# Products of a 64-row block in the two column halves of the TensorE array

### What is the reference?

```python
def layer_inputs(x, norm_g, w_in, b_gate, qn_g, kn_g):
    h = rmsnorm(x, norm_g) @ w_in          # D_MODEL = 1024
    qa, ka, va, za, qb, kb, vb, zb, ga, gb = jnp.split(h, _split_points(), axis=-1)   # 8 x 512, 2 x 1024
    qa = rmsnorm(qa.reshape(B, T, H_A, 2, DK_A), qn_g)
    ka = rmsnorm(ka.reshape(B, T, H_A, 2, DK_A), kn_g)
    ...

def layer_output(x, oa, ob, za, zb, ga, gb, subln_g, lam_init, w_oa, w_ob, w_out):
    oa = (rmsnorm(oa, subln_g) * (1.0 - lam_init)).reshape(B, T, W_A) * jax.nn.silu(za)
    ob = rmsnorm(ob).reshape(B, T, W_B) * jax.nn.silu(zb)
    m = ga * (oa @ w_oa) + gb * (ob @ w_ob)
    return x + m @ w_out
```

### What was edited?

For block 0 each product is written in two pieces of 256 columns. The first piece goes to partitions 0 to 63 of the bank and the second to partitions 64 to 127, both in the bank's columns 0 to 255. The same 64 stationary columns are loaded for each piece. Every reader of such a bank takes two instructions of 256 columns where it took one of 512, and its semaphore rises with the second. Blocks 1 to 16 keep their instructions. Below is the diff; the readers in `rv`, `rk` and `proj` for v are split as in `gate_tanh` and left out.

```diff
@@ -625,6 +625,12 @@
     v_s = dout("v_s", [NS, 512])
     r_s = dout("r_s", [4, 128, 128])
 
+    def pieces(b, bank):
+
+        if b:
+            return [(bank[:, 0:512], slice(0, 512))]
+        return [(bank[0:NS, 0:256], slice(0, 256)), (bank[NS:128, 0:256], slice(256, 512))]
+
     def rows(whole, own, b):
         return own if b == 0 else whole[(b - 1) * 128:b * 128, :]
 
...
@@ -797,8 +803,8 @@
         def mm_tm(bk, b, Wt):
             c0, nt = blk_info(b)
             for kc_ in range(8):
-                ins = e.matmul(banks[bk][0:nt, :], lhsT=XNT[:, kc_, c0:c0 + nt], rhs=Wt[:, kc_, :],
-                               start=(kc_ == 0), stop=(kc_ == 7))
+                for dst, cols in pieces(b, banks[bk]):
+                    ins = e.matmul(dst, lhsT=XNT[:, kc_, c0:c0 + nt], rhs=Wt[:, kc_, cols], start=(kc_ == 0), stop=(kc_ == 7))
             return ins
 
         def gain():
...
@@ -825,8 +831,8 @@
             for part in parts:
                 need("w", what, part)
                 for c in range(4 * part, 4 * part + 4):
-                    ins = e.matmul(banks[bk][0:nt, :], lhsT=XNT[:, c, c0:c0 + nt], rhs=Wt[:, c, :], start=(c == 0),
-                                   stop=(c == 7))
+                    for dst, cols in pieces(b, banks[bk]):
+                        ins = e.matmul(dst, lhsT=XNT[:, c, c0:c0 + nt], rhs=Wt[:, c, cols], start=(c == 0), stop=(c == 7))
             return ins
 
         def begin(b, what, bk):
...
@@ -1091,8 +1097,9 @@
                 take(2 * pair + half, "y", b, half)
                 need("w", "out", half)
                 for c in range(8):
-                    ins = e.matmul(banks[2 * pair + half][0:nt, :], lhsT=mT[:, c, c0:c0 + nt],
-                                   rhs=Wout[half][:, c, :], start=(c == 0), stop=(c == 7))
+                    for dst, cols in pieces(b, banks[2 * pair + half]):
+                        ins = e.matmul(dst, lhsT=mT[:, c, c0:c0 + nt], rhs=Wout[half][:, c, cols], start=(c == 0),
+                                       stop=(c == 7))
                 ins.then_inc(up("y_mm", "y_mm", b, half), 1)
 
         do = {"gain": gain, "xtr": xtr, "begin": begin, "proj": proj, "qtr": qtr, "ktr": ktr, "scores": scores, "values": values, "ct": ct, "za": za, "rq": rq,
...
@@ -1211,8 +1221,9 @@
             e.wait_ge(*at(mm, b))
             if (what, b) in tanh_before:
                 e.wait_ge(*at(*tanh_before[(what, b)]))
-            e.activation(out=tanh[0:nt, :], in_=banks[bk][0:nt, :], func=AF.Tanh, scale=0.5
-                         ).then_inc(up("tanh", what + "_th", b), 1)
+            for src, cols in pieces(b, banks[bk]):
+                ins = e.activation(out=tanh[0:nt, cols], in_=src, func=AF.Tanh, scale=0.5)
+            ins.then_inc(up("tanh", what + "_th", b), 1)
 
         def za(b, bk):
             gate_tanh("za", "za_mm", b, bk)
...
@@ -1343,18 +1356,18 @@
             nt = blk_info(b)[1]
             e.wait_ge(*at("rs8", b, what))
             for one in what:
-                scale = rs8[0:nt, b % 4, root_cols[one]].unsqueeze(2).to_broadcast([nt, 8, 64])
-                src = banks[bq if one == "q" else bkk][0:nt, :].rearrange("p (g d) -> p g d", g=8)
-                if one == "q":
-                    if b >= 3:
-                        e.wait_ge(*at("q_tr", b - 3))
-                    e.tensor_tensor(out=qnb[b % 3][0:nt, :].rearrange("p (g d) -> p g d", g=8), in0=src, in1=scale,
-                                    op=ALU.mult).then_inc(up("qn", "qn", b), 1)
-                else:
-                    if b >= 2:
-                        e.wait_ge(*at("kob", b - 2))
-                    e.tensor_tensor(out=knf[b % 2][0:nt, :].rearrange("p (g d) -> p g d", g=8), in0=src, in1=scale, op=ALU.mult
-                                    ).then_inc(up("knf", "knf", b), 1)
+                if one == "q" and b >= 3:
+                    e.wait_ge(*at("q_tr", b - 3))
+                if one == "k" and b >= 2:
+                    e.wait_ge(*at("kob", b - 2))
+                dst = qnb[b % 3] if one == "q" else knf[b % 2]
+                for src, cols in pieces(b, banks[bq if one == "q" else bkk]):
+                    n = src.shape[1] // 64
+                    g0 = root_cols[one].start + cols.start // 64
+                    scale = rs8[0:nt, b % 4, g0:g0 + n].unsqueeze(2).to_broadcast([nt, n, 64])
+                    ins = e.tensor_tensor(out=dst[0:nt, cols].rearrange("p (g d) -> p g d", d=64),
+                                          in0=src.rearrange("p (g d) -> p g d", d=64), in1=scale, op=ALU.mult)
+                ins.then_inc(up("qn", "qn", b) if one == "q" else up("knf", "knf", b), 1)
 
         def qtr(b):
             nt = blk_info(b)[1]
...
@@ -1380,8 +1393,10 @@
             c0, nt = blk_info(b)
             e.wait_ge(*at(*th))
             if b == 0:
-                return e.scalar_tensor_tensor(out=own[0:nt, :], in0=tanh[0:nt, :], scalar=1.0, in1=banks[bk][0:nt, :],
-                                              op0=ALU.add, op1=ALU.mult)
+                for src, cols in pieces(b, banks[bk]):
+                    ins = e.scalar_tensor_tensor(out=own[0:nt, cols], in0=tanh[0:nt, cols], scalar=1.0, in1=src, op0=ALU.add,
+                                                 op1=ALU.mult)
+                return ins
             return e.scalar_tensor_tensor(out=out[:, :, c0:c0 + 128], in0=tanh.rearrange("p (h d) -> p h d", h=4),
                                           scalar=1.0, in1=banks[bk].rearrange("p (h d) -> p h d", h=4), op0=ALU.add,
                                           op1=ALU.mult)
...
@@ -1596,9 +1614,10 @@
                 if n >= 2:
                     e.wait_ge(*at("y_out", out_order[n - 2], half))
                 e.wait_ge(*at("y_mm", b, half))
-                e.scalar_tensor_tensor(out=yb[(2 * n + half) % 4][0:nt, :], in0=banks[2 * pair + half][0:nt, :], scalar=0.5,
-                                       in1=xres[res_slot(n)][0:nt, half, :], op0=ALU.mult, op1=ALU.add
-                                       ).then_inc(up("y", "y", b, half), 1)
+                for src, cols in pieces(b, banks[2 * pair + half]):
+                    ins = e.scalar_tensor_tensor(out=yb[(2 * n + half) % 4][0:nt, cols], in0=src, scalar=0.5,
+                                                 in1=xres[res_slot(n)][0:nt, half, cols], op0=ALU.mult, op1=ALU.add)
+                ins.then_inc(up("y", "y", b, half), 1)
 
         do = {"gain": gain, "norm": norm, "xtr": xtr, "proj": proj, "roots": roots, "qtr": qtr, "za": za, "rz": rz, "rk": rk, "rt": rt, "rs": rs,
               "ru": ru, "ro": ro, "rb": rb, "ct": ct, "finish": finish, "squares": squares_of, "sf": sf, "gated_a": gated_a,
```

More of the change, by code:

```diff
@@ L1150, in proj @@
                     e.wait_ge(*at("V", b - 2))
-                e.activation(out=vfb[b % 2][0:nt, :], in_=banks[bk][0:nt, :], func=AF.Copy
-                             ).then_inc(up("vfb", "vfb", b), 1)
+                for src, cols in pieces(b, banks[bk]):
+                    ins = e.activation(out=vfb[b % 2][0:nt, cols], in_=src, func=AF.Copy)
+                ins.then_inc(up("vfb", "vfb", b), 1)
                 return
@@ L1158, in proj @@
                 e.wait_ge(*at("ss8", *sq_order[n - 2]))
-            e.activation(out=sq[n % 2][0:nt, :], in_=banks[bk][0:nt, :], func=AF.Square).then_inc(up("sq", "sq", b, what), 1)
+            for src, cols in pieces(b, banks[bk]):
+                ins = e.activation(out=sq[n % 2][0:nt, cols], in_=src, func=AF.Square)
+            ins.then_inc(up("sq", "sq", b, what), 1)
         def roots(b, what, bq, bkk):
@@ L1237, in rv @@
                 e.wait_ge(*at("ro_mm", b - 1))
-            e.activation(out=vb[0:nt, :], in_=banks[bk][0:nt, :], func=AF.Copy).then_inc(up("vb", "vb", b), 1)
+            for src, cols in pieces(b, banks[bk]):
+                ins = e.activation(out=vb[0:nt, cols], in_=src, func=AF.Copy)
+            ins.then_inc(up("vb", "vb", b), 1)
         def ro(b, bk):
@@ L1406, in rk @@
                 e.wait_ge(*at("ru_mm", b - 1))
[L1407 to L1410, removed]
+            for src, cols in pieces(b, banks[bk]):
+                n = src.shape[1] // 128
+                h0 = cols.start // 128
+                ins = e.tensor_tensor(out=khat[0:nt, cols].rearrange("p (h d) -> p h d", d=128),
+                                      in0=src.rearrange("p (h d) -> p h d", d=128),
+                                      in1=zeta[0:nt, h0:h0 + n].unsqueeze(2).to_broadcast([nt, n, 128]), op=ALU.mult)
+            ins.then_inc(up("khat", "khat", b), 1)
         def rt(b, bk):
```

### What does the profiler show before the change?

The page is one execution under the profiler, slowest core; times in us unless marked ns, Lnnn a source line. Parts: engine busy times, 40 slices in busy tenths (PEclk is TensorE's granted clock), DMA queues, the critical chain, the costliest instruction groups (busy, mean ns, idle before and its releaser), DMA issues.

```text
span 728.7 us, 16904 instructions; the slowest of 8 cores (726.2 to 728.7 us)
## 1 busy us (share of the span) xinstructions
PE 679.3 (93%) x5370; PEld 387.3 (53%) x5370; DVE 351.6 (48%) x978; ACT 375.7 (52%) x732; POOL 221.8 (30%) x585
## 2 busy tenths in 40 slices
PE   3989999899999998999999899999999999999997
PEld 1344555356565655656565565654444545666643
DVE  2585777334646364555745665563232224222243
ACT  3375765577667677666767776662422201333300
POOL 2064444604243241232412333254222201222210
PEclk9999999999999999999999999999999999999999
DMA  8946996695040440404130300039900069600033
GB/s 171 179 129 186 249 247 145 128 166 63 3 59 3 59 54 7 60 2 59 21 40 1 67 2 3 1 49 163 203 6 1 0 189 275 187 1 1 1 115 131
DMA packets 40776, 62.48 MB, mean 86 GB/s; under 512 B 19121, under 2 KB 21297, under 8 KB 39922
## 3 DMA queue, kind: packets, MB, share of 16 engines
q0 software_dynamic: 23136, 25.33, 24.8%
q1 hardware_dynamic: 17554, 36.08, 15.4%
HBM read 68.77 MB, written 17.83 MB: 119 GB/s over the span
## 4 chain that ended last, share of the span: by engine, by line
PE 79%; ACT 6%; DVE 6%; issue 5%; DMA 2%; POOL 1%; DVEq 0%; ACTq 0%; POOLq 0%
PE psall L800 14%; PE psall L828 12%; PE psall L1094 8%; PE psall L1062 8%; PE psall L1068 8%; PE psall L1083 8%; PE psall L931 7%; PE psall L891 5%; PE psall L970 3%; ACT TMP L1194 2%; DMA WB<-w_in 2%; PE psall L873 1%; PE psall L817 1%; ACT TMP L1214 1%; PE psall L956 1%
## 5 line engine op out<-in xcount | busy, mean ns | idle before, releaser
L1194 ACT ACTIVATE TMP<-psall,consts 128x768 bf16<-128x768 f32 (+2 forms) x204 | 160.0, 829 | 34.5 <-PE psall L873 19.1
L1586 DVE SCALAR_TENSOR_TENSOR TMP<-TMP,psall 128x512 f32<-128x512 f32 (+2 forms) x80 | 47.4, 595 | 114.5 <-PE psall L1083 55.8
L828 PE MATMUL psall<-WA,XNT 128*128 128x512 bf16 (+1 forms) x408 | 97.3, 393 | 3.8 <-DVE XNT L1329 3.7
L800 PE MATMUL psall<-WB,XNT 128*128 128x512 bf16 (+1 forms) x408 | 96.4, 379 | 4.0 <-DVE TMP L1426 1.6
L1792 POOL TENSOR_TENSOR KVQ<-TMP 128x512 bf16<-128x512 f32 (+2 forms) x40 | 43.1, 1078 | 148.1 <-DVE TMP L1586 148.1
L931 PE MATMUL psall<-KVQ,TMP 128*128 128x129 bf16 x1088 | 85.5, 222 | 2.9 <-DVE TMP L1535 1.6
L1263 ACT ACTIVATE TMP<-psall,consts 128x512 f32<-128x512 f32 (+2 forms) x40 | 24.5, 613 | 106.0 <-PE psall L1062 75.2
L931 PEld LDWEIGHTS psall<-KVQ,TMP 128*128 128x128 bf16 x1088 | 66.1, 98 | 23.6 <-issue 19.0
L828 PEld LDWEIGHTS psall<-WA,XNT 128*128 128x128 bf16 (+1 forms) x408 | 39.8, 101 | 50.9 <-issue 11.2
L891 PE MATMUL psall<-KVQ 64*128 64x384 bf16 (+2 forms) x408 | 54.0, 312 | 8.1 <-ACT TMP L1194 5.7
L800 PEld LDWEIGHTS psall<-WB,XNT 128*128 128x128 bf16 (+1 forms) x408 | 37.7, 98 | 42.3 <-issue 5.9
(11 more groups left out here) (167 smaller groups left out, 1094.3 us busy)
## 6 DMA issues: line engine op xcount, KB each, us to landing
OAB<-x_p SPq DMA_DIRECT2D x15, 512.0 KB, 8.1
y_p<-KVQ SPq DMA_DIRECT2D x24, 256.0 KB, 2.7
KVQ<-x_p SPq DMA_DIRECT2D x9, 512.0 KB, 6.6
k_p<-TMP SPq DMA_DIRECT2D x16, 256.0 KB, 3.0
v_p<-TMP SPq DMA_DIRECT2D x16, 256.0 KB, 4.6
WB<-w_in POOLq DMA_DIRECT2D x16, 256.0 KB, 7.3
WA<-ck POOLq DMA_DIRECT2D x8, 512.0 KB, 7.1
WA<-cv POOLq DMA_DIRECT2D x8, 512.0 KB, 10.0
```

The costliest lines, as they stand in the source:

```text
L800: ins = e.matmul(banks[bk][0:nt, :], lhsT=XNT[:, kc_, c0:c0 + nt], rhs=Wt[:, kc_, :], start=(kc_ == 0), stop=(kc_ == 7))
L828: ins = e.matmul(banks[bk][0:nt, :], lhsT=XNT[:, c, c0:c0 + nt], rhs=Wt[:, c, :], start=(c == 0), stop=(c == 7))
L1194: ins = e.activation(out=p[:, 0:768].rearrange("p (c n) -> p c n", c=2)[:, :, c0:nq], in_=two[:, :, c0:nq], func=AF.Exp, bias=btab[:, col: ...
L1586: e.scalar_tensor_tensor(out=u[i][:, 0:n], in0=th[i][:, 0:n], scalar=1.0, in1=banks[4 * half + 2 + m][:, 0:n], op0=ALU.add, op1=ALU.mult). ...
```

### How long did it take before?

| what | value |
|---|---|
| time, median of 3 runs | 735.13 us (733.84 to 736.94) |
| profiled execution, its slowest core's span | 728.7 us (cores 726.2 to 728.7) |
| granted TensorE clock, all cores | 0.993 to 0.998 |
| busy: TensorE, its weight loads | 679.3 us (93%), 387.3 us (53%) |
| busy: ScalarE, VectorE, GpSimd | 375.7, 351.6, 221.8 us |
| chain that ended last | PE 79%, ACT 6%, DVE 6%, issue 5%, DMA 2% |

### What happened to the run time?

Run time went down by 0.5%.

| | before | after |
|---|---|---|
| time, median of 7 runs each | 735.38 us | 731.26 us |
| ratio, with 95% interval | | 0.995 (0.9927 to 0.9973) |
| profiled execution: slowest core's span (all cores) | 728.7 us (726.2 to 728.7) | 732.6 us (724.7 to 732.6) |
| TensorE busy | 679.3 us | 673.9 us |

The change makes the kernel faster by 3.7 us (0.5% of 735), with an interval of 2.0 to 5.4 us. The profiled execution after happens to have a slow core: its span is longer than before's although the median time is shorter. Stages are, and as medians of the eight cores. In some executions the cores of one die ran at a lower granted clock (0.82 in one of the kernel before, which took 837.7 us); all ratios and means leave these out.

A forecast was written before the change was run, and what follows sets the result against it. TensorE, busy for 93% of the span, was taken to bound the kernel nearly everywhere. Savings of 1.7 (output), 2.8 (middle) and 1.5 us (projections), less 0.3 and 0.3, were netted at 5.4 us: 729.7 us, range 726.5 to 735.5.

The forecast's parts named there:

- this step: Block 0's nine products: a pair of 256-column matmuls side by side takes about half of the old 512-column matmul.
- its two conditions: Block 0's matmuls: pairs overlap, as row halves did; doubled weight loads, 0.06 us apart, fit into a pair's 0.11 us.
- The output term: Output product at the very end: saves 1.7 us, all on the path, gives back about 0.3 us for VectorE's last addition.
- The middle term: Block 0's products in the middle: saves up to 3.8 us, of which 2.8 counted, since TensorE also waits there.
- The projection term: Block 0's q, k, v: 8.9 us shrink by up to 4.4, 1.5 counted; elsewhere ScalarE, VectorE and weight arrival set the pace.
- The strongest way to the other side: Block 0's pairs: column halves take turns; 0.8 us of second starts and 0.2 us per nine split evictions, about 737 us.
- their price beside the output's addition: Block 0's split readers: additional evictions on ScalarE and VectorE cost perhaps 0.3 us more.

### Why the time came out inside the range, and which terms were too large

The prediction was 729.7 us from 735.1 us, a gain of 5.4 us; measured is a gain of 3.7 us (ratio 0.995, interval 0.9927 to 0.9973). The range reached from 726.5 to 735.5 us, so that a kernel as slow as before would have lain in it too; the terms of the sum tell more.

**The main cause is the second column half of the array.** With the same pieces and the same split readers, but both pieces in one half, the kernel was 1.4 us slower than before instead of 3.7 us faster. Side by side, a pair of 256 columns takes 119 ns, and the old matmul of 512 took 225 ns; TensorE's time for block 0 fell from 20.1 to 10.7 us, of which about 1.1 us is a higher granted clock in the executions compared. The prediction had this step right, with its two conditions: that pairs overlap, which it carried over to column halves from pairs in two row halves in the trace before, and that doubled weight loads fit (they pass at one in 52 ns; it read starts 0.06 us apart where its rows show 0.05).

**The output term held.** It was 1.7 us less 0.3 us for the last addition made in two. With the output alone split, the last stage fell by 1.5 us and the time by 2.1 us (1.0 to 3.2). The last addition gave back 0.2 us: VectorE, still busy with the first half's pieces, ended 0.98 us after TensorE and not 0.79.

**The middle term was mis-sized.** The prediction saw up to 3.8 us and counted 2.8, because TensorE also waits in that stage; for the 1.0 us that it took off it had no row. TensorE did save 3.3 us, and with the middle alone split the time fell by only 1.2 us (0.4 to 2.0) and the mean of the cores' spans by 2.2 us (1.7 to 2.7). Three of its four products stand in the first 20 us of the stage, among short waits that a quicker TensorE makes longer: the exponentials (0.9 us of waiting where there was 0.2) and, on some cores, the landing of weights (2.5 and 2.3 us of waiting on two of them, at most 0.9 before). Those three products save 2.5 us of TensorE, and the median core reached the end of that part 0.3 us sooner after the stage's start; the fourth product saves 0.8 us, and the rest of the stage was 1.0 us shorter. An average over the whole stage says nothing of those 20 us.

**The projection term was too large.** It counted 1.5 of 4.4 us; with the projections alone split the time was the same, 1.0002 (0.9987 to 1.0017), and the mean of the cores' spans fell by 0.6 us (0.2 to 1.0). From the first sum of squares of k of block 0 to the copy of block 4's rows, ScalarE and VectorE work through a chain that takes 11.55 to 11.6 us on most cores, before and after and with three quarters of block 0's matmuls for q, k and v left out. Of these products only v lies inside the chain, and TensorE's gain there (3.00 us became 1.06) is worth nothing; the prediction had k there too, which ends ahead of it. With those three quarters left out TensorE saved 5.8 us, and the time fell by 2.3 us (1.0 to 3.6), so about 0.4 of what is saved in the projections counts; where it arises no profile shows. By that rate the change's 4.4 us, 1.1 of them from the clock, would be 1.7 us less whatever the split readers cost, which alone measured 0.5 us (-0.9 to 2.0). That the sum came out at zero and not near one microsecond is inside the intervals and stays open.

**The strongest way to the other side** was that the halves take turns, for about 737 us; its own terms, 0.8 us and nine times 0.2 us, give 737.7. They do not take turns; made to, with both pieces in one half, the kernel took 1.4 us more (0.4 to 2.4). That holds the split readers, so their price beside the output's addition, put at 0.3 us, was probably too low.

The three parts made alone multiply to 0.9972 x 0.9984 x 1.0002 = 0.9958, 3.1 us, inside the interval of the whole change's 3.7 us (2.0 to 5.4).

The split makes TensorE quicker and no reader of PSUM. The Trainium skill warns of this in "TensorEngine Tiling (Array Packing)", section "PSUM Bottleneck": tiling speeds up TensorE and not the reading of PSUM. The trace agrees: ScalarE's reader of 590 ns became two of 380 ns, VectorE's of 683 ns two of 421 ns.

### What carries over to other kernels?

The product here has 64 stationary columns and so uses 128*64 of the array. Writing its moving columns as two pieces into the two column halves nearly halved its time (225 to 119 ns for one slice), at the price of one more instruction for each reader. Price such a gain place by place: take the first wait that a quicker TensorE would meet after each product, not the stage's share of waiting. Here 9.4 us less on TensorE, some 1.1 of them from the clock, gave 3.7 us of time.

### What did the runs show of the hardware?

Two matmuls of 256 columns with the same 64 stationary columns, into the two column halves of one PSUM bank, ran side by side: 119 ns a pair, against 231 ns with both pieces in one half.

Loading weights twice as often cost no time here: 32 loads of 128 x 64 in 1.67 us after, 16 in 3.16 us before.

The granted clock dips on some cores between 30 and 60 us. Before, it was 0.89 from 30 to 45 us on seven of eight cores and 0.77 on the eighth, where it was 0.50, that is 1.2 GHz, from 38 to 42 us. After, two cores show 0.89 there, two show it from 45 to 60 us, and four show 1.00 in both. That is not shown to be the work of the change. With the output alone split, and so the projections as before, three cores show 1.00 in both stretches; with the readers of the projections alone split, and so the matmuls as before, all eight show 1.00 from 30 to 45 us and four 0.89 from 45 to 60. What sets the dip stays open.

The dip has a price. Block 0's v of the kernel before, eight matmuls of 512 columns, took 3.00 us on a core with it, and 1.91 us in the run with the output alone split, on a core at 1.00. After, block 4's sixteen matmuls took longer on core 3, where the clock from 45 to 60 us was 0.89, than on core 6, where it was 1.00. Ahead of this TensorE of core 3 had stood idle for 2.05 us up to 41 us, that of core 6 for 0.90 us up to 39.7 us, both for VectorE. The timeline of core 3:

```profile
48.71 5.30 PE L835 MATMUL psall<-WA,XNT 128*128 128x512 bf16 x16 [1.74 <-DVE XNT L1342]
```

and of core 6:

```profile
47.45 3.61 PE L835 MATMUL psall<-WA,XNT 128*128 128x512 bf16 x16 [1.75 <-DVE XNT L1342]
```

Which core the dip hits in one execution is part of the spread of this stage.
